# The first norm's operand read from a second, host-turned layout of x

### What does this kernel compute?

```python
def _rmsnorm(x, g):
    xf = x.astype(jnp.float32)
    y = xf * lax.rsqrt(jnp.mean(xf * xf, axis=-1, keepdims=True) + NORM_EPS)
    return (y * g.astype(jnp.float32)).astype(x.dtype)

for l in range(DEPTH):
    h = _rmsnorm(x, g_mix[l])
    z = h @ w_in[l]                      # x: 256 x 1024, w_in: 1024 x 2724
    ...                                  # attention from the columns of z
    x = x + y @ w_out[l]
    h = _rmsnorm(x, g_ffn[l])
    ...                                  # feed-forward or experts
return _rmsnorm(x, g_final)
```

### What was edited?

A second input `xT` holds x with the model dimension on the partitions, laid out by the host in the order of the half tiles. It is loaded into memory of `wideT`, a tile that the first mixer uses only later, in three transfers (256 KB, 256 KB, 512 KB) that stand where those of x stood, the first of them now ahead of the constants. VectorE multiplies `xT` by the gains straight from SBUF, so TensorE has no turning to do for the first norm; it waits for `xT` only to time the BUSY matmuls. The rows of x (1 MB, still needed for the squares and the residual) are one transfer behind the first weight chunk and ahead of the second. The order of the first steps on VectorE and ScalarE changes too.

```diff
-PE_START = ("NF.0 BUSY.6 NF.1 BUSY.6 Z.0.0 NF.2 NF.3 Z.1.0 Z.2.0 Z.0.1 Z.1.1 Z.2.1 Z.3".split(), ...
+PE_START = ("TA.0 BUSY.6 TA.1 BUSY.4 Z.0.0 Z.1.0 Z.2.0 Z.0.1 Z.1.1 Z.2.1 Z.3".split(), ...
-DVE_START = ("turned.0 L.0 hTl.0 turned.1 L.1 hTl.1 turned.2 L.2 hTl.2 turned.3 L.3 hTl.3".split(),
+DVE_START = ("turned.0 turned.1 hTl.0 L.0 L.1 hTl.1 turned.2 L.2 hTl.2 turned.3 L.3 hTl.3".split(),
-ACT_START = ("H.0 hTh.0 H.1 hTh.1 H.2 hTh.2 H.3 hTh.3 SQ.0 SQ.1".split(),
+ACT_START = ("hTh.0 H.0 H.1 hTh.1 H.2 hTh.2 H.3 hTh.3 SQ.0 SQ.1".split(),
+        xT = wideT[:, :, :, :].rearrange("p q h n -> p (q h n)").rearrange("p (t a n) -> p t a n", t=TILES, a=2)
...
+            sp.dma_start(xT[:, 0, 0, :], w["xT"][:, 0, 0, :]).then_inc(xT_in[0], 16)
+            (_, shape, _, src), = chunks[0]
             sp.dma_start(const[:, 0:head], w["const"][:, 0:head]).then_inc(first_in, 16)
-            (_, shape, _, src), = chunks[0]
-            sp.dma_start(x[:, 0, xcols(0)], x_rows[:, 0, xcols(0)]).then_inc(x_first, 16)
             for u in range(4):
                 sp.dma_start(slot_view(0, 0, shape)[:, 2 * u:2 * u + 2, :], src[:, 2 * u:2 * u + 2, :]).then_inc(z0_in[u], 16)
                 if u == 0:
-                    sp.dma_start(x[:, 0, xcols(1)], x_rows[:, 0, xcols(1)]).then_inc(x_in[0], 16)
+                    sp.dma_start(xT[:, 0, 1, :], w["xT"][:, 0, 1, :]).then_inc(xT_in[1], 16)
                 elif u == 1:
-                    sp.dma_start(x[:, 1, :], x_rows[:, 1, :]).then_inc(x_in[1], 16)
+                    sp.dma_start(xT[:, 1, :, :], w["xT"][:, 1, :, :]).then_inc(xT_in[2], 16)
+            sp.dma_start(x[:, :, :], x_rows).then_inc(x_in, 16)
             load(1)
...
                     elif step == "SQ":
                         if l == 0:
-                            if at[0] == 0:
-                                act.wait_ge(x_first, 16)
-                            act.wait_ge(x_in[at[0]], 16)
+                            act.wait_ge(x_in, 16)
...
-                dve.wait_ge(hT_ps, 4 * n + b + 1)
+                if n:
+                    dve.wait_ge(hT_ps, 4 * (n - 1) + b + 1)
+                    src = ps[:, 2 + b % 2, :]
+                else:
+                    dve.wait_ge(xT_in[min(b, 2)], 16)
+                    src = xT[:, t, half, :]
...
-                ins.then_inc(g_done, 1)
+                link(ins)
...
+                    elif step == "TA":
+                        pe.wait_ge(xT_in[at[0]], 16)
...
+    x_cols = arrays["x"][0].reshape(TILES, P, 2, KC // 2, P)
+    arrays["xT"] = np.ascontiguousarray(x_cols.transpose(4, 0, 2, 3, 1)).reshape(P, TILES, 2, KC // 2 * P)
```

More of the change, by code:

```diff
@@ L86 @@
 """.split()
-PE_START = ("NF.0 BUSY.6 NF.1 BUSY.6 Z.0.0 NF.2 NF.3 Z.1.0 Z.2.0 Z.0.1 Z.1.1 Z.2.1 Z.3".split(), "NF.0 NF.1 NF.2 NF.3 Z.0.0 Z.0.1 Z.1 Z.2.0 Z.2.1 Z.3".split())
+PE_START = ("TA.0 BUSY.6 TA.1 BUSY.4 Z.0.0 Z.1.0 Z.2.0 Z.0.1 Z.1.1 Z.2.1 Z.3".split(), "NF.0 NF.1 NF.2 NF.3 Z.0.0 Z.0.1 Z.1 Z.2.0 Z.2.1 Z.3".split())
 PE_END = ("W.31.1 NT.3".split(),
           "LG.0.0 LG.0.1 W.31.1 LG.1.0 RK.0 NT.3 XT.0 LG.1.1 XT.1 FILL.2 RK.1 FILL.3 XG.0 XG.1".split())
-DVE_START = ("turned.0 L.0 hTl.0 turned.1 L.1 hTl.1 turned.2 L.2 hTl.2 turned.3 L.3 hTl.3".split(),
+DVE_START = ("turned.0 turned.1 hTl.0 L.0 L.1 hTl.1 turned.2 L.2 hTl.2 turned.3 L.3 hTl.3".split(),
              "turned.0 turned.1 hTl.0 turned.2 hTl.1 turned.3 hTl.2 hTl.3 L.2 L.3".split())
@@ L502, in build @@
         g_cols = cst("gains")
-        x_in = [sem(f"x_in{t}") for t in range(TILES)]
-        x_first = sem("x_first")
+        x_in = sem("x_in")
+        xT_in = [sem(f"xT_in{b}") for b in range(3)]
         warm = sem("warm")
@@ L511, in build @@
         small_in = sem("small_in")
-        g_done = sem("g_done")
         slot_in = [sem(f"slot_in{i}") for i in range(RING)]
@@ L1266, in turned @@
                 t, half = tile_half(n, b)
-                dve.wait_ge(hT_ps, 4 * n + b + 1)
+                if n:
[4 more added lines that the diff above has]
+                    src = xT[:, t, half, :]
                 g = bc(gains(n)[:, 4 * half:4 * half + 4], 2, [P, 4, P])
                 dve.tensor_tensor(hT[:, 4 * half:4 * half + 4, t * P:(t + 1) * P],
-                                  ps[:, 2 + b % 2, :].rearrange("p (c n) -> p c n", c=4), g,
+                                  src.rearrange("p (c n) -> p c n", c=4), g,
                                   ALU.mult).then_inc(hT_done, 1)
@@ L1835, in norm_T @@
                         pe.wait_ge(x_half[n // 2], t + 1)
-                    elif n:
+                    else:
                         pe.wait_ge(x_done, 2 * (n - 1) + t + 1)
[L1838 to L1841, removed]
                     if b >= 2:
```

### What does the profiler show before the change?

One profiled execution on the slowest core, in us unless ns is written; L12 is line 12 of the kernel. 1 busy time (PEld: TensorE's weight loads), 2 busy tenths in 40 slices (PEclk: granted clock), 3 DMA queues, 4 the chain that ended last, 5 costly groups with the idle time before them and its releaser, 6 DMA issues.

```text
span 1407.3 us, 18196 instructions
## 1 busy us (share of the span) xinstructions
PE 1393.3 (99%) x6872; PEld 1165.4 (83%) x6872; DVE 1203.0 (85%) x1450; ACT 1023.4 (73%) x1291; POOL 60.9 (4%) x68
## 2 busy tenths in 40 slices
PE   9999999999999999999999999999999999999997
PEld 8787888888888888888888888888888888888885
DVE  6885766667877999999999999999999999999996
ACT  5764655445764888888878888888887888888885
POOL 0010000000011200100000000000000001000000
PEclk9999999999999999999999999999999999999999
DMA  8714851253616999999999999999999999999960
GB/s 286 276 69 188 329 204 42 91 187 121 238 61 246 411 407 412 395 406 381 368 403 360 380 386 397 373 369 405 373 370 402 369 370 387 397 375 375 413 262 32
DMA packets 187226, 433.42 MB, mean 308 GB/s; under 512 B 7904, under 2 KB 14784, under 8 KB 187136
## 3 DMA queue, kind: packets, MB, share of 16 engines
q1 hardware_dynamic: 183952, 421.93, 79.3%
q0 software_dynamic: 2752, 8.71, 2.1%
q10 hardware_dynamic: 432, 1.57, 0.3%
HBM read 425.75 MB, written 6.46 MB: 307 GB/s over the span
## 4 chain that ended last, share of the span: by engine, by line
PE 98%; ACT 1%; DVE 1%; issue 0%; POOL 0%; POOLq 0%; ACTq 0%; DVEq 0%
PE ps L1857 81%; PE ps L2147 6%; PE ps L2150 3%; PE ps L1983 1%; PE ps L2217 1%; PE ps L1948 1%; PE ps L1964 1%; PE ps L2058 1%; PE ps L2286 1%; PE ps L1848 0%; PE ps L2028 0%; PE ps L2190 0%; PE ps L2178 0%; PE ps L2041 0%; PE ps L2031 0%
## 5 line engine op out<-in xcount | busy, mean ns | idle before, releaser
L1857 PE MATMUL ps<-split,hTs 128*128 128x512 f32 (+2 forms) x3456 | 798.5, 389 | 0.7 <-ACT z L980 0.4
L1857 PEld LDWEIGHTS ps<-split,hTs 128*128 128x128 f32 x3456 | 635.7, 188 | 127.4 <-issue 3.3
L1569 DVE TENSOR_TENSOR split<-ring_a,split 128x1024 fp32r<-128x1024 f32 (+2 forms) x480 | 574.8, 1211 | 85.8 <-ACT split L1084 28.2
L1095 ACT ACTIVATE split<-ring_a 128x1024 fp32r<-128x1024 f32 x384 | 406.8, 1061 | 96.3 <-PE ps L1857 96.2
L1569 DVE TENSOR_TENSOR split<-ring_b,split 128x1024 fp32r<-128x1024 f32 x322 | 389.4, 1222 | 61.9 <-ACT split L1084 30.9
L1857 PE MATMUL ps<-split,acts 128*128 128x512 f32 x1584 | 370.4, 390 | 0.0
L1095 ACT ACTIVATE split<-ring_b 128x1024 fp32r<-128x1024 f32 x288 | 304.7, 1061 | 75.3 <-PE ps L1857 75.3
L1857 PEld LDWEIGHTS ps<-split,acts 128*128 128x128 f32 x1584 | 296.4, 188 | 61.2 <-DVE split L1569 0.2
L2147 PE MATMUL ps<-hTs,split 128*128 128x512 f32 x352 | 88.5, 393 | 1.3 <-DVE hTs L1569 1.3
L2147 PEld LDWEIGHTS ps<-hTs,split 128*128 128x128 f32 x352 | 63.5, 189 | 13.4 <-DVE hTs L1569 2.0
L961 ACT ACTIVATE split<-ring_a 128x1024 fp32r<-128x1024 f32 (+2 forms) x64 | 60.3, 978 | 12.4 <-PE ps L1857 7.6
(11 more groups left out here) (223 smaller groups left out, 679.5 us busy)
## 6 DMA issues: line engine op xcount, KB each, us to landing
ring_a<-in_w_exp_gate SPq DMA_DIRECT2D x32, 2048.0 KB, 10.6
ring_a<-in_w_exp_up SPq DMA_DIRECT2D x32, 2048.0 KB, 10.5
ring_a<-in_w_exp_down SPq DMA_DIRECT2D x32, 2048.0 KB, 11.0
ring_b<-in_w_exp_gate SPq DMA_DIRECT2D x24, 2048.0 KB, 10.2
ring_b<-in_w_exp_up SPq DMA_DIRECT2D x24, 2048.0 KB, 11.1
ring_b<-in_w_exp_down SPq DMA_DIRECT2D x24, 2048.0 KB, 10.7
ring_a<-in_w_in SPq DMA_DIRECT2D x8, 2048.0 KB, 8.5
ring_a<-in_w_out SPq DMA_DIRECT2D x4, 2048.0 KB, 10.8
```

The source lines that it names most:

```text
L1095: act.activation(ex_unit(v)[0], ex_part(c, u), ACT.Copy).then_inc(hi_done, 1)
L1569: dve.tensor_tensor(dst, src, high.bitcast(F32), ALU.subtract).then_inc(signal, 1)
L1857: ins = pe.matmul(dst, a[ia], b[ib], start=(first and i == 0), stop=(last and i == 2))
```

### How fast was the old version?

| what | value |
|---|---|
| time, median of 3 runs (lowest, highest) | 1409.0 us (1408.88, 1411.49) |
| the profiled execution's own time | 1409.19 us |
| its span in the profile | 1407.3 us |
| PE busy | 1393.3 us (99%) |
| DVE busy | 1203.0 us (85%) |
| ACT busy | 1023.4 us (73%) |
| DMA, mean over the span | 308 GB/s |
| granted TensorE clock, mean | 0.999 |
| chain that ended last | PE 98%, ACT 1%, DVE 1% |

### What happened to the run time?

Run time stayed within half a per cent, up by 0.19%.

The changed kernel takes 1412.39 us (median of 12 runs, 1410.54 to 1413.26) where the kernel before takes 1408.88 us (median of 12, 1408.46 to 1411.49). The ratio, from pairs of runs on the same chips, is 1.0019, with a 95% interval of 1.0011 to 1.0026: slower by 1.5 to 3.7 us. The two medians are 3.5 us apart. The ratio stands for less, 2.7 us, and what may pull it down are three of the 12 runs of the kernel before, which took 1411.18, 1411.36 and 1411.49 us where the other nine end at 1409.14.

A forecast was written before the change was run, and what follows sets the result against it. TensorE, 99% busy, was taken to bound the kernel. The late second chunk loses the 0.4 us head start and makes TensorE wait about 1.5 us, softened by some tenths: +1.2 us, 1410.2 us, range 1407.8 to 1412.8.

The forecast's parts named there:

- The turnings are worth nothing: Start of the kernel: 16 turnings go, but the second tile's (1.03 us) ran while TensorE had to wait anyway.
- the head start: Before TensorE's unbroken run at 12.91 us: Z.2.0 may start some 0.4 us earlier, then lost to the late second chunk.
- VectorE's wait for a turned half tile: Before Z.2.0: VectorE no longer waits for PSUM, so Z.2.0 may start some 0.4 us earlier.
- the third unit: Third weight unit, awaited by ScalarE until 10.10 us: lands no sooner, since xT takes as many bytes as x did.
- The late chunk: Second weight chunk: 1.05 MB ahead takes 2.6 us, landing at 18.9; Z.4.0 starts about 21.2 us, TensorE waits about 1.5.
- the sum ended with the wait: At Z.4.0: TensorE waits about 1.5 us, orders behind soften this by some tenths; the sum is +1.2 us.
- The forecast's way to a slower kernel: Whole 2.6 us passes on via z evictions on ScalarE; VectorE loses another microsecond: 1412.8 us; slower by over 0.2%, chance 0.16.
- the slack: Weight chunks after the second: they have more slack than the second; no size given.

### Why was the prediction right in direction and range, and what it left out?

The forecast was 1410.2 us, within 1407.8 to 1412.8, and most likely no change beyond 0.2%. The measured median is 1412.39 us, slower by 0.19% [0.11%, 0.26%]: just inside the 0.2%, and in the upper part of the range. The forecast added 1.2 us; the medians are 3.5 us apart, the profiled spans 2.8.

**The cause.** The change puts 1 MB, the rows of x, ahead of the second weight chunk in the one queue. The chunk comes late, TensorE idles 1.94 us in front of Z.4.0, its first product from that chunk, and in both profiled executions it then gets half its clock for about 3.4 us. That it does so in most of its unprofiled runs too is inferred from their times. With the rows behind the second chunk (the first norm's squares taken from xT, so that they need not wait for the rows, at the price of a wrong factor) the kernel took 1408.88 us against 1408.73 for the kernel before, and TensorE did not wait; with the 1 MB alone added to the kernel before, it took 1412.19 us (median of five runs, two of them at 1409.8).

**The turnings are worth nothing: right in the sum, the head start not shown.** The forecast said that the turnings of the second token tile were done while TensorE had to wait for the third weight unit anyway, and that taking them away would let the unbroken run start 0.4 us sooner. It started at 12.50 us instead of 12.91 in one profiled execution of the changed kernel, but at 12.96 in the other, and at 12.87 with the rows of x out of the way; the kernel before with 1 MB more, which still turns x, began it at 12.06, 12.11 and, with filler matmuls further on, 12.66 us. So the start scatters by more than 0.4 us between executions. VectorE's wait for a turned half tile, 0.70 us before, is gone as forecast, but the third unit came later, where the forecast said no sooner: ScalarE took it at 10.10 us before and at 10.48 and 10.95 in the changed kernel. In time nothing of the turnings can be measured (ratio 0.9999 [0.9990, 1.0009] with the rows out of the way).

**The late chunk: right, and nearly of the size.** The forecast summed the bytes along the rates, added 1.05 MB at 0.41 MB per us and had the chunk land at 18.9 us and Z.4.0 start at 21.2 us. It was taken at 19.14 us and Z.4.0 started at 21.51. In the kernel before, the first product of this form (128x512) starts at 19.86 us, not at 19.6 as said; so the start moved by 1.65 us against the forecast's 1.6. That the two agree so closely is luck: both ends were put 0.3 us too early. In the Trainium skill the page DMA: Bandwidth & Descriptors, section Queues, rings and completion order, says that each DMA engine consumes a ring's descriptors in order; the trace agrees: 1.05 MB put in front moved the chunk's last bytes from 15.5 to 18.3 us.

**The step that failed: the sum ended with the wait.** It took the products behind the wait at their former pace, so what a lower clock would cost them was put at nothing, without a reason. They ran at a granted clock of 0.50 for three windows of 1 us and 0.80 in the fourth. The first product of latents, 48 products on, started 3.3 us later than before (34.12 against 30.82): 1.65 us for the later start of Z.4.0, and 1.65 us, the missing term, for the slower products (the 48 take 12.77 us, and 11.20 at the full clock). On the way from there to the end 0.5 us came back, at 56 us, where the kernel before waited 0.43 us for an eviction of z and the changed one does not:

```profile
56.27 1.63 PE L1857 MATMUL ps<-split,hTs 128*128 128x512 f32 x6 [0.43 <-ACT z L980]
```

The sum is 1.65 + 1.65 - 0.5 = 2.8 us, the difference of the two spans (1410.1 - 1407.3). Without the clock's term it is 1.15 us, which is the forecast's 1.2: what it added up it had right, and one term was missing.

**That it is the clock, and that it counts.** With matmuls of no use filling the wait, the changed kernel's clock stayed at 1.00, and the same 48 products took 11.20 us instead of 12.77, though Z.4.0 started no sooner (21.89 us, after 21.51). From there on nothing absorbs the difference: from the first product of latents to the end of the span it is 1376.0 us without those matmuls (1410.1 - 34.12) and 1376.1 with them (1409.0 - 32.93). The median fell from 1412.39 to 1411.04 us, in different rounds; the ratios to the kernel before do not resolve it (1.0019 and 1.0021), the count of runs at 1411.9 us or more does a little (eight of twelve, then two of ten). The clearer case is the other kernel. Without the filler the executions of the kernel before with 1 MB more fall into two groups, 1409.8 and 1412.2 to 1416.2 us; with it all ten lie from 1409.86 to 1410.43. The changed kernel's 12 runs split likewise: 1410.54 to 1411.19 us in four, with a mean clock of 0.998, and 1411.91 to 1413.26 us in eight, with 0.996 or 0.997. The forecast's 1410.2 lies 0.3 to 1.0 us below the lower group; the median lies in the upper.

**The forecast's way to a slower kernel** had a number close to the result, 1412.8 us, by another mechanism: the whole 2.6 us of the transfer passing on through ScalarE and VectorE. That did not happen. From Z.4.0 on the order of work held, and the later chunks had the slack that the forecast gave them: after 34 us TensorE's waits in the profile are those of the kernel before, less the 0.43 us.

**What stays open.** Which executions lose the clock, and why. Both profiled executions of the changed kernel did, after 1.94 and 1.98 us of idling and two shorter gaps before (1.11 and 0.55 us, 1.10 and 0.98 us); both profiled executions of the kernel before with 1 MB more did not, after 1.68 and 1.72 us and a gap of about 0.2 us. Three unprofiled runs of the latter have the time and the mean clock of a fall. No upper run of that kernel and no lower run of the changed one was caught in a profile, so that the groups are those with and without a fall rests on times and mean clocks. Nor is it known what two high runs in ten (1413.49 and 1414.32 us) met with the wait filled in the changed kernel. The earlier gaps alone do not bring such runs: with the rows of x behind the second chunk gaps of 1.10 and 0.56 us are there, the profile shows the clock at 1.00, and all ten runs lie from 1408.64 to 1409.24 us. But the late chunk is not the only way to a high run either. The kernel before had them in four of the 45 runs that were timed beside the others (1411.18, 1411.36 and twice 1411.49 us; for one of the four a mean clock is on record, 0.995 where the other runs of its round have 0.998 or 0.999), and none of the four was profiled. So a high time by itself does not say that the fall behind Z.4.0 happened.

### What carries over to other kernels?

A transfer that nobody is in a hurry for still has a place in its queue: before adding bytes, sum the rates up to the next thing that TensorE will wait for, and put the new bytes behind it if they can go there. Taking work off the busiest engine gains nothing where that work was done inside a wait. And a new wait on TensorE like this one, of 1.9 us, is to be priced as two numbers: the later start of the products behind it, and what they lose if the clock halves (here 1.65 us each in the profiled execution). Where the wait cannot be avoided, matmuls on data at hand can fill it: the 48 products behind it then took 1.6 us less. Last, a median over runs that fall into two groups hides both; count the groups, in the kernel before too.

### What did the hardware show that was not expected?

The granted clock fell after the wait had ended, not in it: in one profile TensorE resumed at 21.51 us and the clock was 1.00 until about 22, then 0.50; in the other it resumed at 21.97 us and the clock fell after 23. It came back while TensorE worked, near 25.4 and 26.6 us (from the windows of 0.80 and 0.68). In the Trainium skill the page TensorE: Matmul & The Clock Gate, section Part 1: The HAM clock gate (the "warmup" mystery), gives this gate two states, 1.2 GHz and 2.4 GHz, and says that its monitor does not start afresh with the kernel, so that the point where the clock changes varies from run to run. The rows agree in both, with 0.50 and 1.00 as the levels (0.61, 0.68 and 0.80 are windows that hold some of each) and with two places of the fall, 0.5 and 1.3 us after TensorE resumed; the monitor itself is shown by no run here.

The transfers of xT were slower than those of x in the same places. Summed along the rates, 1.75 MB had passed at 8 us in the changed kernel, 1.91 MB in the kernel before, and 1.96 MB in the kernel before with 1 MB more, so some 0.4 us of transfer time went there; ScalarE took the second chunk at 19.14 us in the changed kernel and at 18.51 us in the other. With the wait filled in both, the changed kernel took 1411.04 us and the kernel before with 1 MB more 1410.24. In their profiles Z.4.0 starts at 21.89 and 20.83 us, and the spans are 0.9 us apart, so the later chunk can account for that 0.8 us. Why xT came slower was not tested.
